# Where TensorE makes the values in the stick-breaking stage of a two-block kernel: behind the high suffix product instead of at the end of a step

## The chip, the cores and the metric

The kernel runs on one core of one Trainium2 chip. The metric is the device time of one execution in microseconds (us), taken as the median of several runs. All times inside the execution are microseconds from the start of the profiled span. The engines are named as the profile names them: PE is TensorE (PEld is its weight load), DVE is VectorE, ACT is ScalarE, POOL is GpSimd, SP is the engine that issues DMAs.

## The reference, cut to what matters

The program computes two transformer blocks, one after the other, on 1024 tokens of width 1024 in f32. The change lies in one branch of the second block, the stick-breaking attention with 4 heads of width 128:

```python
def one_block(args):
    qb, bi = args
    z = jnp.einsum('bhqe,bhke->bhqk', qb, kh, preferred_element_type=jnp.float32) / math.sqrt(E)
    q_pos = bi * SB_BLOCK + jnp.arange(SB_BLOCK)
    mask = key_pos[None, :] < q_pos[:, None]
    log_not = jnp.where(mask, jax.nn.log_sigmoid(-z), 0.0)
    excl = lax.cumsum(log_not, axis=3, reverse=True) - log_not
    w = jnp.where(mask, jnp.exp(jax.nn.log_sigmoid(z) + excl), 0.0)
    return jnp.einsum('bhqk,bhke->bhqe', w, vh)
```

For each query, the weight of a key is the sigmoid of its logit, times the product of one minus the sigmoids of all later keys before the query. In logarithms that product is a suffix sum over the keys.

## The kernel before

The stage is the function `stick_branch`. It works with keys on the partitions and queries along the free axis. Its unit of work is a tile of 128 keys by up to 512 queries of one head. `units` lists the 48 tiles: for each pair of heads first the upper half of the queries (key blocks 7 down to 0), then the lower half (key blocks 3 down to 0), and for each key block the two heads in turn, so that units u and u+2 belong to the same head. A tile that touches the diagonal drops the queries in front of it, so the widths of a half run 128, 128, 256, 256, 384, 384, 512, 512, and for the upper half eight more of 512. The four widths at a half's start are the narrow units below; units 0 to 15 and 24 to 39 are the upper halves, 16 to 23 and 40 to 47 the lower ones.

The path of unit u over the engines, with the letters that the text uses for TensorE's parts:

- **L(u)**, the logits (line 3830), one f32 matmul that the chip runs as two instructions, and for a tile on the diagonal a mask matmul (line 3833). It waits until DVE has read unit u-2 out of the same bank.
- ACT makes |z| (line 3902), exp (3903) and ln(1+.) (3904). DVE makes the softplus t (line 3958) and z - t into `d` (3964).
- POOL splits t into a rounded high part `s_hi` (line 3935) and the rest `s_lo` (3937).
- **S(u)**, the high suffix product (line 3845, at a half's start behind a zeroing matmul, 3843), waits for `s_hi`. **E(u)**, the low suffix product (line 3851), waits for `s_lo`. **R(u)**, the rest of the block for the next key block (lines 3862 and 3863), waits until DVE has used the sum.
- DVE subtracts the sum from `d` (line 3971), ACT takes the exponential (3909, the weights).
- **V(u)**, the values (line 3871), one f32 matmul as two instructions, waits for the weights. The first tile of a half (`n == 0`) also waits for `y_ready`: ACT must have copied the finished output of the half before out of the same bank (line 3915, function `emit`).

Each engine's order is written out by hand: a loop over steps u, each engine in its own program, joined by semaphores. TensorE's step u is S(u), L(u+2), E(u), R(u-1), V(u-2). ACT's step u is the weights of u-1, |z|, exp, ln of u+2, and `emit(u-3)`. DVE's step is line 3971 of u, then 3958 and 3964 of u+2. POOL's step is the two splits of u+1. SP only loads two small constants, half of the heads and two weight tiles of the next stage, all at the start. A stage ends with a barrier of all engines, after which the merge stage begins.

Of the kernel before, what the change touches and what calls it, by code (L numbers as in the profile page):

```python
# [3787 lines left out]
def stick_branch(c, io, proj, heads, raw, yT, spare, ident, ones):  # L3788
# [22 lines left out]
    N = len(units)  # L3811
# [7 lines left out]
    def own(u):  # L3819
        return units[u][2] >= 4 * units[u][1]  # L3820

    if True:
        def side_pe(pe):
            def logits(u):
                h, half, kb, q0, n, _ = units[u]
                if u >= 2:
                    pe.wait_ge(d_ready, u - 1)
                if u == N // 2:
                    pe.wait_ge(heads_loaded, 16)
                last = nc.tensor.matmul(c.ps[:, 2 + u % 2, q0:BANK], k_of(h)[:, kb * P:(kb + 1) * P],  # L3830
                                        q_of(h)[:, half * BANK + q0:(half + 1) * BANK], start=True, stop=not own(u), skip_group_check=True)
                if own(u):
                    last = nc.tensor.matmul(c.ps[:, 2 + u % 2, q0:q0 + P], ident[:, :], tri[:, 1, :], start=False, stop=True,
                                            skip_group_check=True)
                last.then_inc(z_ready, 1)

            def sums(u):
                q0, n = units[u][3], units[u][4]
                R = c.ps[:, 4 + u % 2, :]
                if n == 0:  # L3840
                    if u >= 2:
                        pe.wait_ge(arg_ready, u - 1)
                    nc.tensor.matmul(R.rearrange("p (b t) -> p b t", b=4), upto[:, :], zeros[:, :].unsqueeze(1).to_broadcast([P, 4, P]), start=True, stop=False, skip_group_check=True)
                pe.wait_ge(hi_ready, u + 1)
                nc.tensor.matmul(R[:, q0:BANK], later[:, :], s_hi[:, u % 4, q0:BANK], start=False, stop=False, skip_group_check=True)

            def sums_end(u):
                q0 = units[u][3]
                R = c.ps[:, 4 + u % 2, :]
                pe.wait_ge(lo_ready, u + 1)  # L3850
                nc.tensor.matmul(R[:, q0:BANK], later[:, :], s_lo[:, u % 4, q0:BANK], start=False, stop=True,
                                 skip_group_check=True).then_inc(sum_ready, 1)

            def rest_of_block(u):
                q0, n, total = units[u][3:6]
                R = c.ps[:, 4 + u % 2, :]
                pe.wait_ge(arg_ready, u + 1)
                if n == total - 1:
                    pe.wait_ge(r_ready, u)
                    pe.nop().then_inc(r_ready, 1)  # L3860
                    return
                nc.tensor.matmul(R[:, q0:BANK], upto[:, :], s_hi[:, u % 4, q0:BANK], start=False, stop=False, skip_group_check=True)
                nc.tensor.matmul(R[:, q0:BANK], upto[:, :], s_lo[:, u % 4, q0:BANK], start=False, stop=True,
                                 skip_group_check=True).then_inc(r_ready, 1)

            def values(u):
                h, half, kb, q0, n, total = units[u]
                pe.wait_ge(w_ready, u + 1)
                if n == 0 and u >= 2:
                    pe.wait_ge(y_ready, ended[u - 2])  # L3870
                nc.tensor.matmul(c.ps[:, 6 + u % 2, q0:BANK], v[:, kb, h * SB_E:(h + 1) * SB_E], d[:, u % 4, q0:BANK],
                                 start=(n == 0), stop=(n == total - 1), skip_group_check=True).then_inc(pv_ready, 1)
            pe.wait_ge(made, 1)
            for u in range(2):
                logits(u)
            yield
            for u in range(N + 3):
                if u < N:
                    sums(u)
                if u + 2 < N:  # L3880
                    logits(u + 2)
                if u < N:
                    sums_end(u)
                if 1 <= u <= N:
                    rest_of_block(u - 1)
                if 2 <= u < N + 2:
                    values(u - 2)
                yield

        def side_act(act):  # L3890
# [100 lines left out]
    with nc.Block() as block:  # L3991
        @block.sync
        def _(sp):
            side_sp(sp)

        @block.gpsimd
        def _(pool):
            for _ in side_pool(pool):
                pass

        @block.tensor
        def _(pe):
            pe.wait_ge(tri_loaded, 32)
            for _ in side_pe(pe):
                pass

        @block.vector
        def _(dve):
            for _ in side_dve(dve):
                pass  # L4010

        @block.scalar
        def _(act):
            for _ in side_act(act):
                pass
# [795 lines left out]
```

## Time and profile before

| what | us |
|---|---|
| median of 3 runs (lowest to highest) | 3630.35 (3621.66 to 3632.81) |
| the profiled execution: its time | 3618.95 |
| its span in the trace | 3617.1 |
| TensorE busy in the span | 3338.5 (92%) |
| the stick-breaking stage in it | from about 2546 to about 2668 |

TensorE's mean granted clock in that execution is 0.952 of full speed. The profiled execution is a little shorter than the shortest of the three runs. "Busy" of TensorE is a model: matmuls overlap, and the time of one that is shown includes the time in which it waits behind the one in front; the distance from start to start of matmuls in a row tells what each takes of the engine.

### The profile page before, as it was taken

The page shows a single profiled execution, that of the slowest core. Times are in us where ns is not written, and L with a number is a line of the kernel's source. Part 1 is how long each engine was busy: PE and PEld are TensorE (multiplying, and loading weights), DVE is VectorE, ACT ScalarE, POOL GpSimd, SP SyncE. Part 2 cuts the span into 40 slices and gives each one's busy share as a digit, 9 for nine tenths or more (in the row PEclk, how much of TensorE's full clock was granted, in tenths as well). Part 3 has the DMA queues.
Part 4 walks back from the last instruction along what each step waited for, and adds up shares of the span by engine and source line. Part 5 has one row for each costly group of instructions (what it writes and reads, how often), then busy time and mean ns, then how long its engine had stood idle before and what let it go on. Part 6 is the DMA issues. An engine that isn't in the chain of part 4 may idle for free. (4 is left out here: it accounts for less than half of the span.)

```text
span 3617.1 us, 43847 instructions
## 1 busy us (share of the span) xinstructions
PE 3338.5 (92%) x16295; PEld 2675.2 (74%) x16295; DVE 2120.2 (59%) x3004; ACT 1300.8 (36%) x2267; POOL 1306.6 (36%) x1052
## 2 busy tenths in 40 slices
PE   5799999989799999968999999789899979999998
PEld 3577777777688888747888887676567758888886
DVE  5346664454977677884333454376555475555586
ACT  3523333134333334432223333244751243232344
POOL 4111212111655530135454454362435325454111
PEclk7799999889899999989999999889999989999999
DMA  8621112123233337314555434463024423332552
GB/s 254 233 59 45 61 48 91 49 89 121 70 104 107 96 113 266 90 58 133 124 118 110 134 115 148 144 188 100 31 82 146 163 93 102 105 110 92 202 185 97
DMA packets 343085, 422.66 MB, mean 117 GB/s; under 512 B 22006, under 2 KB 249794, under 8 KB 341322
## 3 DMA queue, kind: packets, MB, share of 16 engines
q1 hardware_dynamic: 335752, 396.03, 35.1%
q0 software_dynamic: 6400, 16.94, 1.8%
q10 hardware_dynamic: 722, 6.89, 0.5%
q8 instruction: 131, 2.15, 0.2%
q14 instruction: 80, 0.66, 0.1%
HBM read 296.16 MB, written 122.98 MB: 116 GB/s over the span
## 5 line engine op out<-in xcount | busy, mean ns | idle before, releaser
L2350 POOL TENSOR_TENSOR up_w_lo<-up_w_sum,up_w_hi 128x512 fp32r<-128x512 f32 x176 | 248.4, 1441 | 326.5 <-ACT up_w_hi L2326 324.6
L3339 POOL TENSOR_TENSOR px_w_lo<-px_w_sum,px_w_hi 128x512 fp32r<-128x512 f32 x140 | 208.1, 1516 | 291.8 <-ACT px_w_hi L3163 291.8
L2350 POOL TENSOR_TENSOR up_w_lo<-up_raw,up_w_hi 128x512 fp32r<-128x512 f32 x132 | 201.3, 1540 | 128.5 <-ACT up_w_hi L2326 128.5
L1926 ACT CAST down_hi<-down_room 128x1024 fp32r<-128x1024 f32 x154 | 161.0, 1051 | 210.5 <-PE ps L2206 133.3
L1930 DVE TENSOR_TENSOR down_lo<-down_room,down_hi 128x1024 fp32r<-128x1024 f32 x154 | 190.2, 1240 | 71.0 <-ACT down_hi L1926 69.5
L2326 ACT CAST up_w_hi<-up_w_sum 128x512 fp32r<-128x512 f32 x176 | 99.7, 614 | 323.6 <-DVE up_w_sum L2339 323.6
L768 PE MATMUL ps<-h_hi,stream_hi 128*128 128x512 f32 (+1 forms) x488 | 184.6, 378 | 24.7 <-POOL stream_lo L743 17.4
L2556 PE MATMUL ps<-h_hi_at,up_w_lo 128*128 128x512 f32 x704 | 191.3, 394 | 15.6 <-POOL up_w_lo L2350 15.6
L2556 PE MATMUL ps<-h_hi_at,up_w_hi 128*128 128x512 f32 x704 | 192.6, 396 | 8.0 <-ACT up_w_hi L2326 8.0
L2556 PE MATMUL ps<-h_lo_at,up_w_hi 128*128 128x512 f32 x704 | 189.5, 391 | 0.0
L3163 ACT CAST px_w_hi<-px_w_sum 128x512 fp32r<-128x512 f32 x140 | 79.9, 616 | 303.7 <-DVE px_w_sum L3245 303.7
L768 PE MATMUL ps<-h_hi,stream_lo 128*128 128x512 f32 (+1 forms) x488 | 184.3, 378 | 0.0
L768 PE MATMUL ps<-h_lo,stream_hi 128*128 128x512 f32 (+1 forms) x488 | 183.0, 375 | 0.0
L2168 POOL TENSOR_TENSOR down_room<-down_room 128x512 f32<-128x512 f32 x20 | 40.3, 2015 | 391.7 <-ACT down_room L1963 390.6
L3385 PE MATMUL ps<-xn_hi_at,px_w_hi 128*128 128x512 f32 x560 | 152.6, 395 | 24.3 <-ACT px_w_hi L3163 14.1
L2206 PE MATMUL ps<-down_hi 128*128 128x512 f32 x616 | 167.7, 394 | 3.3 <-ACT down_hi L1926 3.3
L2556 PEld LDWEIGHTS ps<-h_hi_at,up_w_lo 128*128 128x128 f32 x704 | 133.3, 190 | 45.2 <-POOL up_w_lo L2350 17.7
L2206 PE MATMUL ps<-down_hi,down_lo 128*128 128x512 f32 x616 | 165.4, 390 | 0.0
L2206 PE MATMUL ps<-down_lo,down_hi 128*128 128x512 f32 x616 | 164.6, 389 | 0.0
L3339 POOL TENSOR_TENSOR px_w_lo<-px_raw,px_w_hi 128x512 fp32r<-128x512 f32 x105 | 136.4, 1317 | 77.6 <-ACT px_w_hi L3163 77.6
L2556 PEld LDWEIGHTS ps<-h_hi_at,up_w_hi 128*128 128x128 f32 x704 | 134.0, 191 | 38.5 <-ACT up_w_hi L2326 9.7
L3385 PE MATMUL ps<-xn_hi_at,px_w_lo 128*128 128x512 f32 x560 | 151.2, 392 | 5.5 <-POOL px_w_lo L3339 5.5
(605 smaller groups left out, 8176.2 us busy)
## 6 DMA issues: line engine op xcount, KB each, us to landing
up_raw<-in_w_up SPq DMA_DIRECT2D x88, 512.0 KB, 4.2
down_room<-hid_kept SPq DMA_DIRECT2D x154, 256.0 KB, 2.9
hid_kept<-up_out SPq DMA_DIRECT2D x44, 512.0 KB, 3.5
down_room<-in_w_down SPq DMA_DIRECT2D x88, 256.0 KB, 4.3
px_raw<-in_w_in SPq DMA_DIRECT2D x38, 512.0 KB, 5.2
proj_kept<-xT SPq DMA_DIRECT2D x34, 512.0 KB, 6.0
px_raw<-in_w_gate SPq DMA_DIRECT2D x32, 512.0 KB, 5.2
gates_kept<-xT SPq DMA_DIRECT2D x32, 512.0 KB, 6.0
```

What stands on the lines that cost most here:

```text
L768: ins = nc.tensor.matmul(ps[:, self.bank + q % 2, 0:size], w[:, i % 2, k * P:(k + 1) * P], r[:, k, at:at + size], start=(x == 0), stop=(x ...
L1926: nc.scalar.copy(hi[:, u % R], both(u)).then_inc(hi_made, 1)
L1930: nc.vector.tensor_tensor(lo[:, u % R], both(u), hi[:, u % R].bitcast(F32), ALU.subtract).then_inc(rest_made, 1)
L2168: step(nc.gpsimd.tensor_tensor(total(half), sq(half, k - 1) if k == (H + 1 if half else 1) else total(half), sq(half, k), ALU.add))
L2206: ins = nc.tensor.matmul(bank(q, j), a[:, u % R, n, j * P:(j + 1) * P], b[:, u % R, 1 - n, :], start=(k == 0 and r == 0), stop=(k == KH - ...
L2326: nc.scalar.copy(w_hi[:, s, :], source(t, i)).then_inc(hi_made, 1)
L2350: nc.gpsimd.tensor_tensor(w_lo[:, s, :], source(t, i), w_hi[:, s, :].bitcast(F32), ALU.subtract).then_inc(lo_made, 1)
L2556: ins = nc.tensor.matmul(bank(t, i), wp[:, s, k * P:(k + 1) * P], op[:, k], start=(r == 0 and k == 0), stop=(r == 2 and k == H - 1))
L3163: nc.scalar.copy(self.w_hi[:, s, :], self.source(t, i)).then_inc(self.hi_made, 1)
L3339: nc.gpsimd.tensor_tensor(self.w_lo[:, s, :], self.source(t, i), self.w_hi[:, s, :].bitcast(F32), ALU.subtract).then_inc(self.lo_made, 1)
L3385: ins = nc.tensor.matmul(self.bank(t, i), wp[:, s, k * P:(k + 1) * P], op[:, k], start=(r == 0 and k == 0), stop=(r == 2 and k == H - 1))
```

## The change

In TensorE's step the call `values(u - 2)` is moved from the end of the step to the place behind `sums(u)`. Step u is now S(u), V(u-2), L(u+2), E(u), R(u-1). No instruction is added or taken away, no wait is changed, and the programs of the other engines are the same.

```diff
             for u in range(N + 3):
                 if u < N:
                     sums(u)
+                if 2 <= u < N + 2:
+                    values(u - 2)
                 if u + 2 < N:
                     logits(u + 2)
                 if u < N:
                     sums_end(u)
                 if 1 <= u <= N:
                     rest_of_block(u - 1)
-                if 2 <= u < N + 2:
-                    values(u - 2)
                 yield
```

TensorE, in the run of 512-wide units of the first upper half, before (`sb_s_hi,sb_later` is S, `sb_d,xT` is V, `heads` is L, `sb_s_lo,sb_later` is E, `sb_upto` is R):

```order
L3863 MATMUL ps<-sb_s_lo,sb_upto 128x512
L3871 MATMUL ps<-sb_d,xT 128x512
L3845 MATMUL ps<-sb_s_hi,sb_later 128x512
L3830 MATMUL ps<-heads_22116 128x512
L3851 MATMUL ps<-sb_s_lo,sb_later 128x512
```

The same place now:

```order
L3863 MATMUL ps<-sb_s_lo,sb_upto 128x512
L3845 MATMUL ps<-sb_s_hi,sb_later 128x512
L3871 MATMUL ps<-sb_d,xT 128x512
L3830 MATMUL ps<-heads_22116 128x512
L3851 MATMUL ps<-sb_s_lo,sb_later 128x512
```

The values matmul stood in front of S and now stands between S and the logits.

TensorE, at step 18 of the stage, where the first value matmul of a new half is made (128 wide, V(16)) and the logits of unit 20 (384 wide, with the mask matmul of line 3833):

```order
 L3862 MATMUL ps<-sb_s_hi,sb_upto 128x128
 L3863 MATMUL ps<-sb_s_lo,sb_upto 128x128
-L3871 MATMUL ps<-sb_d,xT 128x512
 L3845 MATMUL ps<-sb_s_hi,sb_later 128x256
+L3871 MATMUL ps<-sb_d,xT 128x128
 L3830 MATMUL ps<-heads_22116 128x384
 L3833 MATMUL ps<-sb_tri,ident 128x128
```

V(16), which waits for ACT's copy of the half before, stood behind the logits of unit 20 and now stands in front of them.

## Rows read from the trace of the kernel before

**Rows 1.** Busy time of each engine, TensorE's granted clock and DMA, by stretch

```profile
core 0: us, PE busy (x) PEld busy (x) DVE busy (x) ACT busy (x) POOL busy (x), PEclk, DMA share, GB/s
2546.00:2556.00 10.00, 7.96 (x27) 6.72 (x28) 3.48 (x12) 4.49 (x14) 2.60 (x6) 0.50 0.70 265
...
2586.00:2604.00 18.00, 17.17 (x80) 11.75 (x79) 11.20 (x25) 14.93 (x35) 10.19 (x17) 1.00 0.00 1
```

**Rows 2.** TensorE's instructions in time, wide units: start, us, engine, line, what

```profile
2573.47 0.39 PE L3862 MATMUL ps<-sb_s_hi,sb_upto 128*128 128x512 f32 x1
...
2573.93 1.02 PE L3871 MATMUL ps<-sb_d,xT 128*128 128x512 f32 x2
...
2575.02 1.02 PE L3830 MATMUL ps<-heads 128*128 128x512 f32 x2
...
2576.11 0.40 PE L3862 MATMUL ps<-sb_s_hi,sb_upto 128*128 128x512 f32 x1
```

**Rows 3.** Timeline, unit 6 over the engines up to unit 8 on ACT

```profile
2560.99 0.60 ACT L3902 ACTIVATE sb_t<-ps 128x512 f32<-128x512 f32 x1 [0.68 <-PE ps L3833]
...
2562.94 0.69 DVE L3958 SCALAR_TENSOR_TENSOR sb_t<-ps,sb_t 128x512 f32<-128x512 f32 x1 [1.16 <-ACT sb_t L3904]
...
2563.70 0.61 POOL L3935 CAST sb_s_hi<-sb_t 128x512 fp32r<-128x512 f32 x1 [1.44 <-DVE sb_t L3958]
...
2564.36 0.50 PE L3845 MATMUL ps<-sb_s_hi,sb_later 128*128 128x512 f32 x1 [0.36 <-POOL sb_s_hi L3935]
...
2564.70 1.02 PE L3830 MATMUL ps<-heads 128*128 128x512 f32 x2
...
2565.76 0.60 ACT L3902 ACTIVATE sb_t<-ps 128x512 f32<-128x512 f32 x1 [0.21 <-PE ps L3830]
```

**Rows 4.** ACT's timeline, line 3902 of units 10 and 12

```profile
2570.76 0.60 ACT L3902 ACTIVATE sb_t<-ps 128x512 f32<-128x512 f32 x1
...
2576.08 0.60 ACT L3902 ACTIVATE sb_t<-ps 128x512 f32<-128x512 f32 x1 [0.19 <-PE ps L3830]
```

**Rows 5.** ACT's timeline, units 19 to 23 and the two copies

```profile
2593.09 0.38 ACT L3902 ACTIVATE sb_t<-ps 128x256 f32<-128x256 f32 x1 [0.48 <-PE ps L3833]
...
2594.28 0.57 ACT L3915 COPY yT<-ps 128x512 f32<-128x512 f32 x1
...
2595.27 0.49 ACT L3902 ACTIVATE sb_t<-ps 128x384 f32<-128x384 f32 x1 [0.21 <-PE ps L3833]
...
2596.78 0.57 ACT L3915 COPY yT<-ps 128x512 f32<-128x512 f32 x1
...
2597.56 0.48 ACT L3902 ACTIVATE sb_t<-ps 128x384 f32<-128x384 f32 x1
...
2599.64 0.60 ACT L3902 ACTIVATE sb_t<-ps 128x512 f32<-128x512 f32 x1 [0.18 <-PE ps L3833]
...
2601.92 0.60 ACT L3902 ACTIVATE sb_t<-ps 128x512 f32<-128x512 f32 x1
```

**Rows 6.** TensorE's timeline over the same steps

```profile
2594.20 0.81 PE L3830 MATMUL ps<-heads 128*128 128x384 f32 x2
...
2597.49 0.46 PE L3871 MATMUL ps<-sb_d,xT 128*128 128x128 f32 x2 [0.34 <-ACT yT L3915]
...
2600.36 0.45 PE L3845 MATMUL ps<-sb_s_hi,sb_later 128*128 128x384 f32 x1
2600.64 1.02 PE L3830 MATMUL ps<-heads 128*128 128x512 f32 x2
```

**Rows 7.** TensorE's waits in the stage: us in total, times, longest

```profile
PE ps L3845 <- POOL sb_s_hi L3935: 2.1, 6, 0.7
PE ps L3851 <- POOL sb_s_lo L3937: 2.0, 4, 0.9
PE ps L3871 <- ACT yT L3915: 1.0, 3, 0.4
```

## The prediction

> **What bounds the kernel now.** Only one stage of about 122 us is touched, and a barrier of all engines ends it, so what the stage loses or gains arrives at the end of the program in full. I read first the stretches of the stage, then TensorE's timeline in it, then the path of single units over the engines, last TensorE's waits.
>
> In the 512-wide units TensorE is the bound. [Rows 2] show one whole step: from the start of R's first pass (2573.47) to the same pass of the next step (2576.11) 2.64 us pass. The two passes of R take 0.46 (2573.47 to 2573.93), so one pass takes 0.23. From V to L, with S between them, 1.09 pass (2573.93 to 2575.02), so V takes 0.86, and L, of the same form, as much. S, E and R are four passes: 4 x 0.23 + 2 x 0.86 = 2.64. That is the whole step: TensorE streams without a gap, and no order of the same matmuls can be shorter there. What an order can do is make the engine wait.
>
> The second limit lies close behind it: the chain that leads from the logits of a unit back to the logits two units later. [Rows 3] show it where TensorE did wait for it. ACT starts unit 6 at 2560.99, DVE follows 1.95 later (2562.94), POOL 0.76 later (2563.70), S(6) 0.66 later (2564.36, after 0.36 of idle time). So from a 512-wide unit's start on ACT to its S there are 3.37 us. Then 0.34 to L(8) (2564.70) and 1.06 to unit 8 on ACT (2565.76). Together 4.77 us for two units. Two steps of TensorE's own work are 5.28. The chain has 0.51 us of room, and that room is there because only S itself stands between the arrival of `s_hi` and the next logits.
>
> **The change part by part.** Nothing is added or removed; each of the 48 V is moved past one S, and relative to S past L, E and R as well. No DMA moves, and SP's, POOL's, ACT's and DVE's programs keep their order. Three things follow.
>
> (a) V enters the chain in the wide units. L(u+2) now stands behind V(u-2), which stands behind S(u). The chain of two units becomes 4.77 + 0.86 = 5.63 us, against 5.28 of work. The room of 0.51 turns into a lack of 0.35, and S waits for `s_hi` that long in every pair of units. Pair by pair in the first upper half, each against its distance on ACT before: units 6 to 8 took 4.77 and the V between is 384 wide (three quarters of 0.86, 0.64): +0.64. Units 8 to 10 took 5.00 (2565.76 in [rows 3] to 2570.76 in [rows 4]) and become 5.63: +0.63. Units 10 to 12 took 5.32 [rows 4]: +0.31. Units 12 to 14 and 14 to 16 at the steady 5.28: +0.35 each. Units 4 to 6 have the same chain with a 256-wide V: +0.43, an estimate by width. Sum +2.7. The second upper half has four such pairs, at +0.35 when steady and up to +0.63 behind the narrow units; two of each would be 2.0, and I take 1.6, since the step in front has already waited. (a) is +4.3.
>
> (b) V's own wait now stands in front of the logits. The first V of a new half waits for ACT's copy of the last output, and ACT makes that copy only after |z|, exp and ln of a unit whose logits it needs first. Before, this wait came at the end of a step, behind the logits, and cost 1.0 in all, three times [rows 7]. Now L(20), E(18) and R(17) queue behind V(16), and L(21) with its followers behind V(17); ACT waits for these logits. ACT starts unit 19, and its copy comes 1.19 later (2593.09 to 2594.28, [rows 5]); from a copy's start to the V that waits for it 0.71 pass (2596.78 in [rows 5], 2597.49 in [rows 6]); the 128-wide V takes a quarter of 0.86, 0.2; from L(20) to unit 20 on ACT 1.07 (2594.20 in [rows 6], 2595.27 in [rows 5]). Sum 3.17, and it was 2.18: +0.99. Unit 20 to 21 likewise: 1.51 to the copy (2595.27 to 2596.78), then 0.71 + 0.2 + 1.07 = 3.49, and it was 2.29 (2595.27 to 2597.56): +1.20. What is late next: L(22). It follows L(21) by TensorE's own work (0.86 + 0.12 + 0.23 + 0.17 + 0.43 = 1.81, by width), and unit 22 starts 1.28 behind its logits (2600.64 to 2601.92, the same form), so unit 21 to 22 takes 1.81 + 1.28 - 1.07 = 2.02, and it was 2.08: -0.06. Then S(21) waits for its chain: 2.80 from unit 21 on ACT to S(21) (2597.56 to 2600.36), 0.28 to the next matmul, V(19) 0.43, 1.28: 4.79, less the 2.02 that unit 22 used: 2.77, and it was 2.28 (2599.64 to 2601.92): +0.49. The turn costs 0.99 + 1.20 - 0.06 + 0.49 = +2.6. There are three such turns (into units 16, 24 and 40), as the three waits in [rows 7] say: (b) is +7.9.
>
> (c) E(u) no longer waits for `s_lo`: V now lies between S and E. [Rows 7] give these waits 2.0 us in four places. Two of them lie at the end of the stage, where the last E still waits for the last `s_lo`, and in the others S or L comes later by more than E waited. I take nothing for it, and the 2.0 is the lower bound's share.
>
> Sum: 4.3 + 7.9 = **+12.2 us**, bounds +10 (the 2.0 of (c) in full) and +14 (each of the four wide pairs after a turn at +0.63, and +0.3 at each turn for the units of width 128 behind it). The profiled execution of 3618.95 us would become 3631.2. The three runs lie higher, at a median of 3630.35, and the stage is the same in them as far as one trace can say, so I forecast **3642.5 us**.
>
> All of this is priced at the full clock. [Rows 1] show a granted clock of 1.00 in the stretch with such a turn (2586 to 2604, TensorE busy 17.17 of 18 us), and 0.50 in the stage's first 10 us, after 6 us in which TensorE had idled. The changed turn leaves TensorE some 1.5 us of matmul work in 3.49 us. The Trainium skill ("TensorE: Matmul & The Clock Gate", Part 1: The HAM clock gate) says that the slow clock is the default state and that activity releases it. By the row the sum is 12.2; by that rule a turn could fall to 1.2 GHz, which is the second case below. The trace agrees in its first 10 us, and no row here shows a stretch of this kind.
>
> **The rivals.** *The clock falls in the turns.* V and L of two steps, about 1.1 us of work in each, would take twice as long on the chain, 2.2 us, and up to 3.5 with the step behind: three turns +6.6 to +10.5. That gives 3649 to 3653, one turn alone 3645. For it speaks the loose work in the turns, against it that the turn of [rows 1] kept its clock although it has waits too.
>
> *V fills the wait for `s_lo`, and S does not wait.* This is the other side. If the chain from logits to `s_hi` were shorter than I read it, by at least the 0.35 us by which 5.63 exceeds 5.28, V would simply take the place in which E waits. Then (a) is gone, the 2.0 of (c) is gained, the last +0.49 of each turn goes too, and +4.4 is left: 3634.8, which is within 0.3%. Against it: S did wait for `s_hi` six times [rows 7], so this chain does bind as soon as something stands in it.
>
> *The copy's wait does not bite.* If V(16) and V(17) found their bank free, (b) shrinks to its last part, 1.5, and the sum is +5.8: 3636.1. It would need ACT to copy 1 us earlier; its order does not allow that.
>
> *The change does nothing*: the order of TensorE's instructions has changed as written, so only a TensorE that lets L pass a waiting V would give 3630.
>
> **How the numbers follow.** Chances: the forecast 0.62; the clock 0.18; one of the two parts only (the second and third rival) 0.16; nothing or a gain of up to 2 us 0.04. A measurement of this kernel can tell about 0.3%, that is 10.9 us, from no change. The forecast of 12.2 lies just above this line, and by its bounds and the spread of the runs (11 us between three) about seven in ten of its cases come out above it: 0.43. With the clock's 0.18 slower has 0.61; within 0.3% has the rest, 0.19 + 0.16 + 0.03, 0.38; faster 0.01. The range goes from 3633 (the forecast's lower bound on runs as low as the fastest ones, and most of the third group) to 3651 (one or two turns at the slow clock).
>
> **What would show it.** In the trace after: TensorE's waits at line 3845 for `s_hi` grow from 2.1 to some 6 or 8 us, those at line 3871 for the copy from 1.0 to some 4 to 7, and those at line 3851 fall. The distance of line 3902 on ACT over two wide units is 5.6 instead of 5.28. Units 19 to 20 and 20 to 21 lie 3.2 and 3.5 apart instead of 2.18 and 2.29. The stage, from unit 0 on ACT to the last V, is some 12 us longer, and the rest of the program is as long as before. Wrong would be: wide pairs still at 5.28 (then (a) falls), turns under 2.5 (then (b) falls), a granted clock under 1.00 between 2586 and 2660 (then the clock has to be priced).

## The result, and the profile after

The changed kernel takes 3640.38 us (median of 7 runs, 3636.73 to 3642.72), the kernel before in the same runs 3625.66 (3619.64 to 3632.81). The ratio is 1.0038, with a 95% interval of 1.0026 to 1.0050: slower, by 13.8 us at the ratio, where +12.2 were forecast. The profiled execution of the changed kernel took 3642.72 us:

```profile
span 3640.9 us, 43847 instructions
PE 3349.4 (92%) x16295; PEld 2676.0 (73%) x16295; DVE 2121.1 (58%) x3004; ACT 1301.5 (36%) x2267; POOL 1305.7 (36%) x1052
```

The instructions are as many as before, and the share of busy time of TensorE has not changed either. Two profiled executions are no measure of the program: these two lie 23.8 us apart in their spans, and 9.4 of that fall outside the stage, on code that is the same. So the stage is compared with itself. Its length here is the time from the first |z| on ACT (line 3902) to the end of the last V on TensorE (line 3871). In the trace before:

```profile
2548.82 0.28 ACT L3902 ACTIVATE sb_t<-ps 128x128 f32<-128x128 f32 x1 [3.34 <-PE ps L3833]
...
2664.49 1.95 PE L3871 MATMUL ps<-sb_d,xT 128*128 128x512 f32 x4 [0.29 <-PEq L3860]
```

These are 2548.82 and 2666.44, so 117.62 us. In the trace after:

```profile
2553.84 0.28 ACT L3902 ACTIVATE sb_t<-ps 128x128 f32<-128x128 f32 x1 [3.32 <-PE ps L3833]
...
2684.76 1.12 PE L3871 MATMUL ps<-sb_d,xT 128*128 128x512 f32 x2 [0.65 <-ACT sb_d L3909]
```

That is 2685.88 - 2553.84 = 132.04 us, 14.4 more: the whole loss lies in the stage.

A little of this length is not the change's. In both traces the stage begins at a granted clock of 0.50, and the clock rises at a different time. Over the first 8 us from the first |z|, before and after (columns as in [rows 1]), and the start of unit 4 on ACT, before and after:

```profile
2548.82:2556.82 8.00, 7.55 (x29) 6.15 (x29) 3.46 (x11) 4.72 (x15) 3.00 (x7) 0.55 0.52 213
2553.84:2561.84 8.00, 7.31 (x32) 5.85 (x32) 3.69 (x11) 5.12 (x16) 3.30 (x8) 0.69 0.52 215
```

```profile
2556.61 0.49 ACT L3902 ACTIVATE sb_t<-ps 128x384 f32<-128x384 f32 x1 [0.59 <-PE ps L3833]
2561.20 0.49 ACT L3902 ACTIVATE sb_t<-ps 128x384 f32<-128x384 f32 x1 [0.45 <-PE ps L3833]
```

Unit 4 starts 7.79 us behind the first |z| before and 7.36 now, although the only V that the change puts in front of its logits can't make it earlier. From unit 4 on, 109.83 us became 124.68: 14.9 more. Both lengths are given for each experiment below.

TensorE's waits in the stage, which answer to [rows 7] (us in total, times, longest):

```profile
PE ps L3871 <- ACT yT L3915: 9.1, 6, 1.8
...
PE ps L3845 <- POOL sb_s_hi L3935: 4.8, 10, 0.8
...
PE ps L3851 <- POOL sb_s_lo L3937: 0.4, 2, 0.2
```

V's wait for ACT's copy went from 1.0 to 9.1 us, and it comes six times instead of three. S's wait for `s_hi` went from 2.1 to 4.8. E's wait for `s_lo` fell from 2.0 to 0.4: V does fill it, and that bought next to nothing: the stage's end, where most of this wait lay, became 0.3 us shorter.

ACT's line 3902 of units 10 and 12, which answer to [rows 4]:

```profile
2577.05 0.60 ACT L3902 ACTIVATE sb_t<-ps 128x512 f32<-128x512 f32 x1 [0.85 <-PE ps L3830]
...
2582.68 0.60 ACT L3902 ACTIVATE sb_t<-ps 128x512 f32<-128x512 f32 x1 [0.55 <-PE ps L3830]
```

The pair takes 5.63 us, the sum 4.77 + 0.86 to the hundredth. The other wide pairs of both upper halves take 5.63 or 5.64 as soon as the V between them is 512 wide (5.42 to 5.51 with 384). One pair is out of line: units 9 to 11 take 5.93, and why was not followed up.

The second turn, into unit 24, with units 27 to 29 on ACT and TensorE's V between (it answers to [rows 5] and [rows 6]; the lines are put in order of time from the two engines' timelines):

```profile
2622.06 0.38 ACT L3902 ACTIVATE sb_t<-ps 128x256 f32<-128x256 f32 x1 [0.49 <-PE ps L3833]
2623.25 0.57 ACT L3915 COPY yT<-ps 128x512 f32<-128x512 f32 x1
```

```profile
2623.96 0.46 PE L3871 MATMUL ps<-sb_d,xT 128*128 128x128 f32 x2 [1.23 <-ACT yT L3915]
2624.26 0.81 PE L3830 MATMUL ps<-xT 128*128 128x384 f32 x2
```

```profile
2625.32 0.49 ACT L3902 ACTIVATE sb_t<-ps 128x384 f32<-128x384 f32 x1 [1.30 <-PE ps L3833]
2626.83 0.57 ACT L3915 COPY yT<-ps 128x512 f32<-128x512 f32 x1
2628.91 0.49 ACT L3902 ACTIVATE sb_t<-ps 128x384 f32<-128x384 f32 x1 [1.19 <-PE ps L3833]
```

ACT starts unit 27, makes its three steps and the copy 1.19 later; V starts 0.71 behind the copy's start, after 1.23 us of an idle TensorE; the logits follow at 0.30, unit 28 at 1.06. Together 3.26 us where 2.18 stood, and the next step takes 3.59 instead of 2.29.

In the first and the third turn something else came in. TensorE's granted clock by stretch (columns as in [rows 1]): two stretches of the first turn, two of the second, one of the third:

```profile
2602.00:2606.00 4.00, 2.08 (x13) 1.68 (x13) 1.62 (x4) 2.51 (x6) 1.38 (x3) 1.00 0.01 2
2606.00:2610.00 4.00, 4.00 (x14) 2.96 (x13) 1.64 (x4) 1.84 (x4) 1.60 (x3) 0.57 0.00 0
2623.84:2627.84 4.00, 2.08 (x13) 1.68 (x13) 1.63 (x4) 2.51 (x6) 1.38 (x3) 1.00 0.00 0
2626.00:2630.00 4.00, 2.46 (x13) 2.03 (x14) 1.53 (x3) 2.71 (x7) 1.51 (x2) 1.00 0.00 0
2670.00:2674.00 4.00, 3.25 (x12) 2.75 (x13) 1.54 (x3) 2.23 (x6) 1.50 (x2) 0.68 0.01 4
```

A clock of 0.57 over 4 us is 1.2 GHz for 3.4 of them. In the stretch ahead of it TensorE had been busy 2.08 of 4 us. The third line is the same place of the second turn (both begin 1.78 us behind the turn's first unit on ACT): TensorE was busy 2.08 of 4 us there too, with as many instructions, and the clock stayed at 2.4 GHz behind it. What the slow clock does to the logits of unit 22, which begin in it, beside those of unit 23, at the full one:

```profile
2608.95 1.54 PE L3830 MATMUL ps<-heads 128*128 128x512 f32 x2
...
2611.56 1.02 PE L3830 MATMUL ps<-heads 128*128 128x512 f32 x2
```

### The profile page after: what moved, and what is told of

The parts are those of the page before. It is cut to its first block and busy times, and to the rows that moved or that the text cites. A ratio compares the mean times of both kernels' runs of the same rounds, so it can differ in the third digit from the quotient of the medians.

```text
span 3640.9 us, 43847 instructions
## 1 busy us (share of the span) xinstructions
PE 3349.4 (92%) x16295; PEld 2676.0 (73%) x16295; DVE 2121.1 (58%) x3004; ACT 1301.5 (36%) x2267; POOL 1305.7 (36%) x1052
```

## The experiments

Two parts were claimed to make the loss, (a) V inside the chain of the wide units and (b) the copy's wait in front of the logits, and the trace added a third, the clock in the turns. The rivals: the chain alone, the copy alone, TensorE being slower in the new order itself, or any V ahead of E being harmful.

The stage in one table (us; the fourth column is the difference from before counted from the start of unit 4 on ACT, without the first units at the slow clock; the last two columns are the steps from unit 19 to 20 and 20 to 21 on ACT):

| kernel | stage | against before | the same from unit 4 | wide pair | 19 to 20 | 20 to 21 |
|---|---|---|---|---|---|---|
| before | 117.62 | | | 5.28 | 2.18 | 2.29 |
| changed | 132.04 | +14.4 | +14.9 | 5.63 | 3.27 | 3.89 |
| first V of a half late | 121.85 | +4.2 | +4.9 | 5.63 | 1.87 | 2.28 |
| only the first V moved | 125.36 | +7.7 | +8.2 | 5.28 | 3.26 | 4.59 |
| copy early | 122.99 | +5.4 | +4.8 | 5.63 | 1.86 | 1.91 |
| without ln | 117.72 | +0.1 | +1.2 | 5.28 | 2.81 | 3.03 |
| filler in the wait | 130.55 | +12.9 | +12.3 | 5.63 | 3.20 | 3.53 |
| V behind the logits | 115.44 | -2.2 | -2.5 | 5.29 | 2.18 | 2.29 |
| the same, copy early | 114.88 | -2.7 | -2.6 | 5.28 | 1.97 | 1.82 |

The start of unit 4 lies between 6.67 and 8.38 us behind the first |z| in these traces, so differences of about 1 us between two stages say something only from unit 4 on.

**The two parts, each alone.** First the change without the tile that starts a half:

```diff
-                if 2 <= u < N + 2:
+                if 2 <= u < N + 2 and units[u - 2][4]:
                     values(u - 2)
...
+                if 2 <= u < N + 2 and not units[u - 2][4]:
+                    values(u - 2)
                 yield
```

> The changed kernel, but the first value tile of each half (the one that waits for ACT's copy) stays at the end of its step as before; all other V stand behind S. 'The stage' is the distance from the first |z| on ACT (line 3902) to the end of the last V on TensorE: 117.6 us before, 132.1 changed. Theory (two parts, the V in the chain of the wide units and the copy's wait in front of the logits, and a clock that falls in the turns because of the second): only the first part is left, the stage is 122 to 123 us (about +5), wide pairs on ACT still 5.63 apart, units 19 to 20 and 20 to 21 back at 2.2 and 2.3, the granted clock 1.00 throughout the turns; the time is 0.1 to 0.2% above before. Rival (the chain of logits and s_hi alone makes the loss everywhere, the copy's wait is only where it shows): the stage stays at 129 us or more. Rival (the copy's wait is all): the stage is back at 118.

The stage took 121.85 us, +4.2 (+4.9 from unit 4). The wide pairs stayed at 5.63, the clock is 1.00 from 2596 to 2612, and the copy's wait is nearly gone:

```profile
PE ps L3871 <- ACT yT L3917: 0.6, 3, 0.2
```

The time is 1.0017 of before (1.0008 to 1.0026). Part (a) is there and about its size; the two rivals that made one cause of it are out.

Then the other half, with the two conditions exchanged:

> The other half of the change alone: only the first value tile of each half stands behind S, in front of the logits; all other V stay at the end of the step. Theory: wide pairs on ACT are back at 5.28, units 19 to 20 and 20 to 21 take about 3.2 and 3.5 us, the stage is 124 to 125 us at the full clock (+7) and up to 128 where the clock falls to half in one or two turns; the time is 0.2 to 0.3% above before. Rival (the wide chain is the loss): the stage is 121 us or less.

The stage took 125.36 us, +7.7 (+8.2 from unit 4). The wide pairs are back at 5.28. In the second and third turn the steps are 3.27 and 3.58, as in the changed kernel's turn at the full clock; in the first they are 3.26 and 4.59, with the slow clock there (0.64 between 2608 and 2612). The time is 1.0015 (1.0006 to 1.0024). From unit 4 on the two halves alone make 4.9 + 8.2 = 13.1, together 14.9: they don't add up by 1.8 us, and the section on the prediction says where that lies.

**The cause of part (b).** The order of TensorE stays changed, and ACT's copy moves:

```diff
                 if 1 <= u <= N:
                     weights(u - 1)
-                if u + 2 < N:
-                    soft(u + 2)
                 if u >= 3:
                     emit(u - 3)
+                if u + 2 < N:
+                    soft(u + 2)
```

> The changed kernel with V where the change puts it, and ACT's copy of a finished half made before |z|, exp and ln of its step instead of behind them. Theory: the copy no longer hangs on the logits that wait behind V, so V's waits for it fall from 9.1 us to under 2, the turns lose at most half a us each against before in their first steps, and the stage is 123 to 124 us (+5 to +6); clock 1.00 in the turns. Rival (V(16) and V(17) are late for another reason, their weights or the bank): the stage stays at 130 us or more and V's wait keeps its size under another name.

V's wait for the copy is gone from the list, the stage took 122.99 us, +5.4 as expected (+4.8 from unit 4, as much as with the first V late), and S waits 8.0 us for `s_hi`:

```profile
PE ps L3845 <- POOL sb_s_hi L3935: 8.0, 16, 1.0
```

So V was late because the copy stood behind |z|, exp and ln of a unit whose logits V itself held back. The time is 1.0003 (0.9995 to 1.0012), a little less than +4.8 us (0.13%) would give; the rest of the program is the same code, and why it does not show is open.

**The cause of part (a).** If the chain from the logits to `s_hi` makes the wide pairs 5.63, a shorter chain must bring back 5.28 with the order unchanged:

```diff
                 step(nc.scalar.activation(x, c.ps[:, 2 + u % 2, q0:BANK], ACT.Abs))
-                step(nc.scalar.activation(x, x, ACT.Exp, scale=-1.0))
-                nc.scalar.activation(x, x, ACT.Ln, bias=1.0).then_inc(l_ready, 1)
+                nc.scalar.activation(x, x, ACT.Exp, scale=-1.0).then_inc(l_ready, 1)
```

> The changed kernel, with ACT's third step left out (line 3904, ln(1+.)), so that the softplus is not the reference's. The order of TensorE is the changed one. ACT's part of the chain is 0.66 us shorter in a wide unit, so the chain of two wide units is 5.63 - 0.66 = 4.97, under the 5.28 of TensorE's work. Theory: wide pairs on ACT lie 5.28 apart, S waits for s_hi under 2 us in all instead of 4.8, and the turns keep their copy's wait (units 20 to 21 on ACT about 2.9 to 3). Stage about 119 us at the full clock. Rival (the changed order costs TensorE itself something, for example a slower V or L behind S): the wide pairs stay at 5.6.

The wide pairs took 5.28, S's wait for `s_hi` fell to next to nothing, and the copy's wait stayed:

```profile
PE ps L3871 <- ACT yT L3914: 6.8, 6, 1.2
...
PE ps L3845 <- POOL sb_s_hi L3934: 0.2, 1, 0.2
```

The stage took 117.72 us, 1.3 less than expected; its length is no measure against before, since the missing ln shortens the path of the narrow units as well. In the wide units the order as such costs TensorE nothing: with the chain below its own work it runs at 5.28. What stands in the way is the chain.

**The clock in the turns.** Extra work of no use in front of the waiting V:

```diff
                 pe.wait_ge(w_ready, u + 1)
                 if n == 0 and u >= 2:
+                    for _ in range(4):
+                        nc.tensor.matmul(c.ps[:, 0, :].rearrange("p (b t) -> p b t", b=4), upto[:, :], zeros[:, :].unsqueeze(1).to_broadcast([P, 4, P]), start=True, stop=True, skip_group_check=True)
                     pe.wait_ge(y_ready, ended[u - 2])
```

> The changed kernel, with four matmuls of zeros, 512 wide, into an unused bank ahead of each V that starts a half (0.92 us of extra work, twice in each turn, in front of the wait for ACT's copy of 1.2 and 1.8 us). Theory: the extra matmuls lie in the waits and cost nothing, and they keep TensorE busy, so that the granted clock stays at 1.00 in all three turns; unit 20 to 21 and 21 to 22 take 3.5 and 2.05 us in each turn (in the changed kernel 3.89 and 3.37 in the first turn and 4.09 and 3.17 in the third, where a record of half clock lies, and 3.58 and 2.05 in the second, without one). The stage is 130 to 131 us against 132.1. Rival (the clock falls at this place whatever TensorE does, or the longer steps have another cause): the steps stay at 3.9 and 3.3 and the stage is 132 us or more.

The clock stayed at full speed in all three turns:

```profile
2595.00:2612.00 17.00, 15.40 (x72) 10.81 (x72) 8.52 (x21) 12.04 (x29) 8.28 (x14) 1.00 0.01 1
2612.00:2634.00 22.00, 19.78 (x94) 13.73 (x92) 12.54 (x27) 15.94 (x36) 11.13 (x17) 1.00 0.00 1
2655.00:2680.00 25.00, 22.40 (x98) 14.66 (x97) 14.60 (x30) 17.82 (x39) 13.13 (x20) 1.00 0.00 1
```

All three turns now have the same four steps, 3.20, 3.52, 2.05 and 2.76 us, together 1.2 less than in each of the two slow turns of the changed kernel and 0.1 less than in its other one. The stage took 130.55, 1.5 less than the changed kernel although it does more. But its first 8 us ran at a lower mean clock than the changed kernel's (0.51 against 0.69), where the filler has not yet come in:

```profile
2553.80:2561.80 8.00, 7.54 (x26) 6.06 (x26) 3.43 (x10) 4.51 (x14) 3.01 (x7) 0.51 0.51 211
```

From unit 4 on it is 2.5 us shorter, and that is the slow clock's share of the loss, 1.2 in each of two turns. That the idle TensorE made the clock fall is likely and not shown: with these waits unfilled the clock fell in three of six turns (the changed kernel and the one with only the first V moved), with the filler in none of three, in one execution each. The time is 1.0038 (1.0023 to 1.0053): 2.5 us are beyond what the runs tell.

**V one place further on.** The order S(u), L(u+2), V(u-2), E(u), R(u-1):

```diff
                 if u < N:
                     sums(u)
-                if 2 <= u < N + 2:
-                    values(u - 2)
                 if u + 2 < N:
                     logits(u + 2)
+                if 2 <= u < N + 2:
+                    values(u - 2)
                 if u < N:
                     sums_end(u)
```

> V one place further on: S(u), L(u+2), V(u-2), E(u), R(u-1). Theory: the logits follow S at once again, so the chain of two wide units is 4.77 and the work of 5.28 sets the pace as before; the copy's wait stands behind the logits; and V now fills the time in which E waited for s_lo. The stage is 115 to 116 us (2 to 2.5 less than before), TensorE's waits at E under 1 us. The time is 0.05 to 0.1% under before, which the runs may not resolve. Rival (any V ahead of E is harmful, because E and with it the sums and the weights come later): the stage is 120 us or more.

The stage took 115.44 us, -2.2 (-2.5 from unit 4), with these waits:

```profile
PE ps L3871 <- ACT yT L3915: 2.1, 3, 0.7
PE ps L3845 <- POOL sb_s_hi L3935: 2.0, 6, 0.7
...
PE ps L3851 <- POOL sb_s_lo L3937: 0.4, 2, 0.2
```

E's wait is filled as in the changed kernel, and S waits as little as before. That the filled wait is the gain is not shown. These are E's four waits before:

```profile
2604.37 0.50 PE L3851 MATMUL ps<-sb_s_lo,sb_later 128*128 128x512 f32 x1 [0.41 <-POOL sb_s_lo L3937]
2645.13 0.50 PE L3851 MATMUL ps<-sb_s_lo,sb_later 128*128 128x512 f32 x1 [0.15 <-POOL sb_s_lo L3937]
2660.76 0.50 PE L3851 MATMUL ps<-sb_s_lo,sb_later 128*128 128x512 f32 x1 [0.86 <-POOL sb_s_lo L3937]
2663.05 0.50 PE L3851 MATMUL ps<-sb_s_lo,sb_later 128*128 128x512 f32 x1 [0.56 <-POOL sb_s_lo L3937]
```

The last two lie at the stage's end, which became 0.3 us shorter. Of the 2.5, 1.9 lie where one half passes into the next (0.6 to 0.7 in each of units 16 to 19, 23 to 27 and 40 to 43), and E had waited only 0.6 there in all. What V behind the logits saves in these places was not tested by itself.

The time is 0.9986 of before (0.9975 to 0.9996). It was measured again:

> The order S, L, V, E, R once more, for its time: theory from the stage (115.4 us against 117.6) 0.06% under before; the first measurement gave 0.14% under, with an interval of 0.1 to either side. Rival (that measurement was the spread of the runs): within 0.05% of before.

Again 0.9986 (0.9975 to 0.9997), with a stage of 115.49, -2.5 from unit 4 as in the first measurement. The stage accounts for 0.07 of the 0.14%; the interval reaches that far, and the excess was not followed up. This order beats both kernels.

Last, with the early copy as well:

> The order S, L, V, E, R with ACT's copy of a finished half made ahead of |z|, exp and ln. Behind the logits V still waited 2.1 us in three places for the copy. Theory: that wait lies beside the chain from logits to s_hi, so it goes and S waits for s_hi longer instead (from 2.0 us to 3 or 4); the stage is 115.2 to 115.6 us, as without the early copy. Rival (V's wait is on the path even behind the logits): the stage is 114 us or less.

The stage took 114.88 us, 0.6 less than 115.49, where nothing was expected and 1.5 by the rival. But 0.46 of that lie ahead of unit 4, where the clock rose earlier; from unit 4 on the stage is 0.15 shorter, which is what the theory said. V's wait is gone, and S's rose to 4.7 us:

```profile
PE ps L3845 <- POOL sb_s_hi L3935: 4.7, 9, 0.7
```

The wait that was taken away came back one instruction earlier. The time is 0.9994 (0.9984 to 1.0004), so the runs don't tell it from before.

## Why the prediction was right, point by point

- *TensorE is the bound in the wide units, with the chain close behind.* Right. The chain read from one place of the trace, 4.77, plus V's 0.86 gave 5.63, and the trace after shows 5.63. The run without ln shows that it is this chain: 0.66 us less on ACT, and the pairs are at 5.28 in the same order.
- *Part (a), +4.3.* Right in the changed kernel: the first upper half (units 4 to 16) lost 2.6 us, forecast 2.7, and the second (units 31 to 40, behind its turn) 1.7, forecast 1.6. One pair was misread: units 14 to 16 stood at 5.00 before, not at the steady 5.28, and lost 0.22 instead of 0.35. Alone, with no turn's wait ahead of it, the second half lost 2.1, so that (a) is +4.9 from unit 4; that the whole stage of that run shows +4.2 is luck, an earlier rise of the clock at its start.
- *Part (b), +7.9, three turns of +2.6.* The mechanism was right, and the six waits for the copy show it. Its size was a little low: the four steps were forecast at 3.17, 3.49, 2.02 and 2.77 us, and measured 3.26, 3.59, 2.04 and 2.75 in the turn at full clock, +2.8 a turn. What was taken too short is the way from a V that had to wait to the logits: 0.30 (2623.96 to 2624.26) instead of a quarter of 0.86.
- *The waits that would show it.* The directions were right, two sizes were not: S's waits for `s_hi` came to 4.8 us, not 6 or 8, and V's for the copy to 9.1, not 4 to 7, since it waits twice in each turn, 1.23 and 1.80.
- *Part (c), nothing.* Nearly right: E's waits fell by 1.6 us, and the stage gained 0.3 at its end. The gain of V behind the logits can't be put down to the same filling, as its waits above show.
- *The clock.* This was a rival with a chance of 0.18, as if it excluded the forecast. It came in two of the three turns of the profiled execution, beside everything forecast. Its price was put too high: at 2.2 to 3.5 us a turn two turns would have cost 4.4 or more, and the run with the filler puts them at 2.5 together, counted from unit 4. The first turn's four steps show where the rest went. They take 3.27 + 3.89 + 3.37 + 2.24 = 12.77 us against 11.64 in the second turn: +1.1. The slow logits made unit 22 1.3 us later, but then S(21) no longer had to wait, and the fourth step gave 0.5 back.
- *V fills the wait and S does not wait; the copy's wait does not bite.* Neither happened. Each was shown to be a condition, though: with a shorter chain the wide pairs are back at 5.28, with an early copy the turns cost 0.1 each. The price of the first, +4.4, stays untested, since the run without ln has other steps shortened too. The second was priced at +5.8, of which 1.5 were to stay in the turns; they did not, and +4.8 from unit 4 is (a) alone.
- *The time.* 3642.5 was forecast on the median of three runs; over seven runs the kernel before came out 4.7 lower, at 3625.66, and the increment 1.6 to 2.5 higher (by the ratio and by the medians). The two misses nearly cancel, so the 2.1 us between forecast and measurement flatter the forecast; the increment is the honest measure. In the traces it is made up of 12.3 us at the full clock (the run with the filler, from unit 4), against the 12.2 forecast, 2.5 from the slow clock in two turns, and 0.4 less from the clock's earlier rise at the stage's start: 14.4. The forecast named the first of the three as its sum and the second as a rival.
- *The 1.8 us by which the two parts don't add up.* The four steps of the three turns account for 2.1: 1.1 is the slow clock in the third turn, which came in the first turn of both kernels but in the third of the changed one alone, and 0.3 lies in each turn, whose third and fourth step take 2.04 and 2.75 with both parts and 1.81 and 2.56 with (b) alone at the full clock. In the other direction the second upper half lost 0.4 less behind a turn than without one. That the third and fourth step are longer because V stands in the chain of all units is a reading that was not tested by itself.

## What to carry to other kernels

When an engine is full, moving one of its instructions can't gain, but it can lengthen a loop through the other engines: add the moved instruction's time to the loop that it now stands in, and compare with the engine's own work over the same number of steps. Before filling a wait with something else, ask which of the instructions behind it starts the longest chain, and put the filler behind that one; here one place further on turned +14.4 us into -2.2. When two traces of a stage are compared to a microsecond, count from a place where the clock has risen in both. An instruction that itself waits for another engine should not stand in front of the one that this engine is waiting for: V held back the logits that ACT had to work through before it could make the copy that V waited for.

## What the runs showed of the hardware

Waits of 1.2 and 1.8 us, with TensorE busy 2.08 of 4.00 us, were followed by 3.4 us at 1.2 GHz, in the first and third turn of the changed kernel; in its second turn the same waits, with 2.08 of 4.00 us at the same place, were not. With only the first V moved the clock fell in the first turn and not in the other two. So these numbers give no rule. With four matmuls of zeros in each of these waits the clock stayed at 2.4 GHz in all three turns, and the stage became 2.5 us shorter from unit 4 on by doing more work. At the stage's start, behind about 6.2 us of an idle TensorE and with the same first instructions, the clock rose some 7 us after the first |z| in the trace before (0.55 over 8 us) and some 5 us after it in the trace after (0.69). That a clock record can change within one stage between turns that run the same instructions was not expected, and it means that a cost read from one of several alike turns needs the granted clock beside it.
